# FFN1's input norm with the tokens in the partitions, and the plain pairs' down weights laid out by output tile

**Trace summary.** How to read it: one execution, slowest core, us unless ns; L and a number is a source line. 1 busy time by engine, 2 the same in 40 slices (tenths; PEclk the granted TensorE clock), 3 DMA queues, 4 the chain that set the end, 5 groups by cost and what they waited for, 6 DMA issues and landing times. The chain is left out here.

```text
span 569.0 us, 9745 instructions; the slowest of 8 cores (565.3 to 569.0 us)
## 1 busy us (share of the span) xinstructions
PE 549.7 (97%) x4099; PEld 469.9 (83%) x4099; DVE 380.4 (67%) x488; ACT 212.4 (37%) x302; POOL 45.3 (8%) x25
## 2 busy tenths in 40 slices
PE   8999999799999999999999999999999999999976
PEld 7999999799999999999999999985987746533321
DVE  4899987797988889797988986572866473200000
ACT  5836523333424434133424432053723657030000
POOL 0024000000000000000000100050183200000000
PEclk8999999799999999999999999999999999999999
DMA  7953114622324241421324231499995879999996
GB/s 213 317 185 102 38 38 134 199 75 60 133 69 149 75 149 42 145 75 55 139 68 149 75 130 36 130 311 322 318 330 191 264 243 330 341 338 313 333 326 229
DMA packets 31211, 101.99 MB, mean 179 GB/s; under 512 B 3648, under 2 KB 5184, under 8 KB 31168
## 3 DMA queue, kind: packets, MB, share of 16 engines
q1 hardware_dynamic: 30480, 100.82, 54.6%
q10 hardware_dynamic: 688, 0.56, 0.3%
HBM read 100.56 MB, written 0.26 MB: 177 GB/s over the span
## 5 line engine op out<-in xcount | busy, mean ns | idle before, releaser
L646 PE MATMUL ps<-xo_hi,slot_lo 128*128 128x264 f32 x288 | 82.1, 285 | 0.0
L646 PE MATMUL ps<-xo_hi,w_op_b 128*128 128x264 f32 x252 | 72.8, 289 | 2.9 <-DVE hid L1764 2.9
L646 PE MATMUL ps<-xo_lo,w_op_b 128*128 128x264 f32 x252 | 73.0, 290 | 0.0
L1731 DVE SCALAR_TENSOR_TENSOR h<-ps,h 128x528 f32<-128x528 f32 x80 | 56.0, 701 | 23.7 <-PE ps L835 17.4
L646 PE MATMUL ps<-xo_lo,w_op_a 128*128 128x264 f32 x252 | 71.6, 284 | 0.0
L646 PE MATMUL ps<-xo_hi,w_op_a 128*128 128x264 f32 x252 | 71.3, 283 | 0.0
L646 PEld LDWEIGHTS ps<-xo_hi,slot_lo 128*128 128x128 f32 x288 | 54.8, 190 | 0.0
L835 PE MATMUL ps<-hid_lo,down_hi 128*128 128x264 f32 x256 | 51.9, 284 | 0.0
L835 PE MATMUL ps<-hid_hi,slot_lo 128*128 128x264 f32 x256 | 51.9, 284 | 0.0
L835 PE MATMUL ps<-hid_hi,down_hi 128*128 128x264 f32 x256 | 51.6, 283 | 0.0
L1338 ACT ACTIVATE hid_hi<-hid 128x528 fp32r<-128x528 f32 x20 | 12.9, 646 | 103.2 <-PE ps L835 75.3
(11 more groups left out here) (336 smaller groups left out, 1191.0 us busy)
## 6 DMA issues: line engine op xcount, KB each, us to landing
slot<-weights SPq DMA_DIRECT2D x162, 512.0 KB, 10.0
slot<-weights SPq DMA_DIRECT2D x19, 384.0 KB, 17.5
slot<-weights SPq DMA_DIRECT2D x8, 448.0 KB, 4.5
h<-xT SPq DMA_DIRECT2D x8, 264.0 KB, 8.0
slot<-weights SPq DMA_DIRECT2D x5, 256.0 KB, 8.2
m_k<-rot ACTq DMA_DIRECT2D x2, 264.0 KB, 11.1
na_bias<-bias SPq DMA_DIRECT2D x1, 416.0 KB, 9.4
out<-merged SPq DMA_DIRECT2D x1, 256.0 KB, 2.0
```

The costliest lines, as they stand in the source:

```text
L646: mm = nc.tensor.matmul(dst, x, y, start=first and n == 0, stop=last and n == 2)
L1731: stt(two(h[:, m, :]), banks(b), 0.5, two(h[:, m, :]), mul, add).then_inc(h_added, 1)
```

**Starting point.**

| what | value |
|---|---|
| time, median of 3 runs | 573.36 us (572.95 to 574.03) |
| profiled execution, whole | 570.84 us |
| its span on the slowest core (core 3) | 569.0 us |
| spans of the eight cores | 565.3 to 569.0 us |
| TensorE busy in core 3 | 549.7 us (97%) |
| VectorE / ScalarE / GpSimd busy in core 3 | 380.4 / 212.4 / 45.3 us |
| TensorE waiting in core 3, longest kind | 5.5 us for weights in the last stage, 2.9 us for VectorE once |

**Reference program.**

```python
def rmsnorm(x, g):
    y = xf * lax.rsqrt(jnp.mean(xf * xf, axis=-1, keepdims=True) + EPS)
    return (y * g.astype(jnp.float32)).astype(x.dtype)

def swiglu(x, w_gate, w_up, w_down):
    return (jax.nn.silu(x @ w_gate) * (x @ w_up)) @ w_down

h = h + 0.5 * swiglu(rmsnorm(h, ffn1_norm[l]), ffn1_w_gate[l], ffn1_w_up[l], ffn1_w_down[l])
```

**Modification.** First, the norm. The sums of squares are made with the tokens in the partitions: six products with `sq_sum[:, 88c:88c+88]` as the stationary operand and two columns of `ones` as the moving one leave an 88x12 tile in PSUM, of which each sum stands in two columns. Root and reciprocal are taken of this tile. VectorE then writes `diagonals` (88x528), six 88x88 diagonal matrices side by side with the reciprocals on them, made from the identity `eye`, which comes with the constants (`load_c`). Seven input tiles into g1 (`RSTD_AT = 7`), TensorE multiplies `ones` (88x128) with them in two products of 264 columns, the new job n2, and ScalarE copies the result out of PSUM to `rstd`. u1 waits for that copy.

Second, the down weights of the plain pairs. Piece dk now holds, for output tiles 2k and 2k+1, the 128x128 blocks of all four hidden tiles. `piece_list` says accordingly that dk is last used by job d1.(2k+1), and the products of a job wait for the splits of their own piece.

```diff
+RSTD_AT = 7
+CHUNK = 88
 PLAIN_BANKS = {"g0": (0, 1), "u0": (2, 3), "n1": (4, 5), "n2": (4, 5), "g1": (6, 7), "u1": (4, 5),
...
-        pieces += [(n, PIECE, f"d{PLAIN - 1}.7" if n[0] == "d" else n)]
+        pieces += [(n, PIECE, f"d{PLAIN - 1}.{2 * int(n[1:]) + 1}" if n[0] == "d" else n)]
...
             def square_sums():
                 pe.wait_ge(ev("x_sq_summed"), 1)
-                for a in range(2):
-                    mm = nc.tensor.matmul(banks(PLAIN_BANKS["n1"])[:, a, :], ones[:], sq_sum[:, a * HALF:(a + 1) * HALF],
+                for c in range(T // CHUNK):
+                    mm = nc.tensor.matmul(x_sums[:, 2 * c:2 * c + 2], sq_sum[:, CHUNK * c:CHUNK * (c + 1)], ones[:, 0:2],
                                           start=True, stop=True)
                 end(mm)
+            def spread_rstd():
+                pe.wait_ge(ev("x_sq_summed"), 2)
+                for a in range(2):
+                    mm = nc.tensor.matmul(banks(PLAIN_BANKS["n2"])[:, a, :], ones[0:CHUNK, :],
+                                          diagonals[:, a * HALF:(a + 1) * HALF], start=True, stop=True)
+                end(mm)
...
                 if name == "u1":
-                    pe.wait_ge(ev("rms_read"), 1)
+                    pe.wait_ge(rstd_ready, 1)
...
+                    if name == "g1" and k == RSTD_AT:
+                        spread_rstd()
...
-                        w = weight(f"d{i}", m)[0 if hi else 1]
+                        w = weight(f"d{m // 2}", 2 * PLAIN * (m % 2) + i)[0 if hi else 1]
...
-                split_done(pe, "d1")
                 for m in range(AHEAD):
+                    split_done(pe, f"d{m // 2}")
...
                         pe.wait_ge(hid_split, 2 * PLAIN)
-                        split_done(pe, "d3")
+                    split_done(pe, f"d{m // 2}")
...
             def root_of_squares():
                 job(act, "n1")
-                nc.scalar.activation(two(rms[:]), banks(PLAIN_BANKS["n1"]), root, bias=eps[:, 0:1], scale=1.0 / D
+                nc.scalar.activation(rstd[0:CHUNK, 0:2 * T // CHUNK], x_sums, root, bias=eps[0:CHUNK, 0:1], scale=1.0 / D
                                      ).then_inc(ev("rms_read"), 1)
+            def rstd_out():
+                job(act, "n2")
+                nc.scalar.activation(two(rstd[:]), banks(PLAIN_BANKS["n2"]), copy).then_inc(rstd_ready, 1)
...
             def reciprocal_of_root():
                 eng.wait_ge(ev("rms_read"), 1)
-                recip(rstd[:], rms[:]).then_inc(rstd_ready, 1)
+                eng.wait_ge(load_c, CONSTS)
+                cols = rstd[0:CHUNK, 0:2 * T // CHUNK]
+                recip(cols, cols).then_inc(sq_added, 1)
+                added[0] += 1
+                eng.wait_ge(sq_added, added[0])
+                tt(diagonals[:].rearrange("p (n c) -> p n c", c=CHUNK),
+                   eye[0:CHUNK, 0:CHUNK].unsqueeze(1).broadcast_to([CHUNK, T // CHUNK, CHUNK]),
+                   rstd[0:CHUNK, 0:2 * T // CHUNK:2].unsqueeze(2).broadcast_to([CHUNK, T // CHUNK, CHUNK]), mul
+                   ).then_inc(ev("x_sq_summed"), 1)
...
+    for k in range(2 * PLAIN):
+        piece[f"d{k}"] = np.concatenate([rows(down, i)[:, P * m:P * m + P] for m in (2 * k, 2 * k + 1)
+                                         for i in range(2 * PLAIN)], 1)
```

More of the change, by code:

```diff
@@ L91 @@
 BANK_OF = {"a": {1: 0, 7: 0, 2: 1, 5: 1, 3: 1, 6: 2, 4: 2}, "b": {1: 3, 7: 3, 2: 4, 5: 4, 3: 4, 6: 5, 4: 5}}
-PLAIN_BANKS = {"g0": (0, 1), "u0": (2, 3), "n1": (4, 5), "g1": (6, 7), "u1": (4, 5),
+PLAIN_BANKS = {"g0": (0, 1), "u0": (2, 3), "n1": (4, 5), "n2": (4, 5), "g1": (6, 7), "u1": (4, 5),
                "g2": (0, 1), "u2": (2, 3), "g3": (6, 7), "u3": (4, 5)}
@@ L107, in job_list @@
 def job_list():
-    jobs = [(n, None) for n in ("g0", "u0", "n1", "g1", "u1")]
+    jobs = [(n, None) for n in ("g0", "u0", "n1") + (("n2", "g1") if RSTD_AT < DK else ("g1", "n2")) + ("u1",)]
     jobs += [(n, None) for n in ("g2", "u2", "g3", "u3")]
@@ L282, in build @@
         rms = at("rms", hid_hi_at + 8 * SPLIT + TILE, [P, T])
+        diagonals = at("diagonals", hid_hi_at + 8 * SPLIT + TILE, [CHUNK, T])
         rstd_at = take(TILE)
@@ L448, in build @@
         ps = ctx.enter_context(nc.psum_tensor("ps", [P, 8, 512], F32))
+        x_sums = ps[0:CHUNK, PLAIN_BANKS["n1"][0], 0:2 * T // CHUNK]
         load_x = [sem(f"load_x{m}") for m in range(DK)]
@@ L763, in square_sums @@
                 pe.wait_ge(ev("x_sq_summed"), 1)
-                for a in range(2):
-                    mm = nc.tensor.matmul(banks(PLAIN_BANKS["n1"])[:, a, :], ones[:], sq_sum[:, a * HALF:(a + 1) * HALF],
+                for c in range(T // CHUNK):
+                    mm = nc.tensor.matmul(x_sums[:, 2 * c:2 * c + 2], sq_sum[:, CHUNK * c:CHUNK * (c + 1)], ones[:, 0:2],
                                           start=True, stop=True)
                 end(mm)
+            def spread_rstd():
[4 more added lines that the diff above has]
+                end(mm)
             begin("n1")
+            begin("n2")
             def plain(name):
@@ L783, in plain @@
                         square_sums()
+                    if name == "g1" and k == RSTD_AT:
+                        spread_rstd()
                     mm = three_passes(banks(PLAIN_BANKS[name]), weight(name, k), x_tile(k), k == 0, k == DK - 1)
                 end(mm)
+                if name == "g1" and RSTD_AT == DK:
+                    spread_rstd()
             def pair1(parts, block):
@@ L1382, in _ @@
             root_of_squares()
+            rstd_out()
             plain_silu(0)
@@ L1702, in reciprocal_of_root, with rstd_spread @@
                 eng.wait_ge(ev("rms_read"), 1)
-                recip(rstd[:], rms[:]).then_inc(rstd_ready, 1)
+                eng.wait_ge(load_c, CONSTS)
[7 more added lines that the diff above has]
+                   ).then_inc(ev("x_sq_summed"), 1)
+            def rstd_spread():
                 eng.wait_ge(rstd_ready, 1)
@@ L1838, in _ @@
             reciprocal_of_root()
+            rstd_spread()
             normed(0)
```

**Forecast.** TensorE, busy nearly throughout, in the slowest cores 3 and 6, with a stall near 100 us. Core sums -3.45 and -3.0, 0.5 given back for the tail: slowest span down 2.6; 573.36 - 2.6 = 570.8 us, range 568.9 to 572.8.

**Effect.** Change in run time: -0.31%.

The changed kernel takes 571.84 us (median of 20 runs), the kernel before 573.12 us beside it; the ratio is 0.9969, 95% interval 0.9957 to 0.9981, a gain of 1.8 us (1.1 to 2.5). In a later batch the ratio was 0.9961 (0.9946 to 0.9977), a gain of 2.2 us. Forecast were 570.8 us and a gain of 2.6. The profiled execution took 574.34 us in all, 4.0 beyond its slowest span.

The account below looks back on a forecast made before the run.

Parts of the forecast that it names:

- The early release: Down-weight slots freed earlier, so g6 and g7 land before VectorE asks: -4.15 us in core 3, -3.1 in core 6, 0 in core 0.
- The wait and the lower clock behind it: TensorE's 2.9 us wait for VectorE near 100 us, then 3.5 us (core 3) or 1.75 us (core 6) at lower clock.
- the 0.7 us for the second pair: TensorE's wait for VectorE's `pair1_lo` at line 1721, forecast to vanish: -0.7 us in every core, bounds -0.7 and 0.
- VectorE's relief: VectorE's 3.45 us reciprocal becomes about 0.26 + 0.69 us, taking away the `pair1_lo` wait: -0.7 us in every core.
- The norm on TensorE: Small sums, diagonal products and copy before u1 make g2 start later: +1.4 us in core 3, +0.8 in cores 6 and 0.
- The rival of the clock: TensorE idles 1.9 us before the diagonals in core 6; the clock falls, costing 1.75 to 3.5 us: 572.5 to 574.3; chance 0.14.
- the likeliest one: The forecast case itself, with its bounds 569.0 to 572.0 us; chance 0.65, all of it faster.
- The clock under 1 between 28 and 40 us: Sign of being wrong: a granted clock under 1 in that stretch, around the new wait ahead of u1.
- VectorE stays late: Rival: VectorE's earlier start only goes to waiting for GpSimd's 6.16 us product, so the `pair1_lo` wait stays: 571.5 us; chance 0.08.
- another core bounds the timed runs: Rival: the unprofiled runs' slowest core has at most a 1.6 us wait, so the gain is 1.1 us: 572.3 us; chance 0.09.
- The tail, 0.5 us: From line 847 to the end, a core that comes later waits less for weights: 0.5 us given back, bounds 0 and 1.4.
- The base of the sum: The profiled execution of the kernel before, 570.84 us in all against a median of 573.36; the gain was taken as the same.

**Why the prediction was right or wrong.**

- **The early release: right.** The wait and the lower clock behind it are gone in every core, and the release alone makes the difference between 0.9988 and 0.9948. The stretch from g2 to line 869 became shorter by 1.0, 5.2 and 4.15 us in cores 0, 3 and 6; forecast, with the 0.7 us for the second pair, were 0.7, 4.85 and 3.8. The counterpart of line 1741 begins between 95.4 and 96.8 us in seven cores and at 98.2 in core 5.
- **VectorE's relief: right that the 0.7 us wait goes**, in all cores, but part of the credit is TensorE's lateness: with the old norm and an early root 0.4 us of the wait stay, and the time is lower all the same.
- **The norm on TensorE: right where g2's piece is early, wrong where it is late. This is the step that failed.** Core 3 had +1.4 forecast and got 36.17 - 34.75 = 1.42 us, in part by luck: the forecast had TensorE come last, at 28.45, but the sums took 0.89 us in place of 1.0, and the products with the diagonals started at 28.36, 2.27 us after the split of g2, some 0.2 after TensorE was ready. "Core 0 is like core 6: +0.8" became +2.2, core 6 itself got -0.07, as its root came at 27.33 us where the forecast took 28.30, and core 5, which I had not treated apart, got +3.4, with 1.98 us of wait and 1.65 us of clock in it. I had the chain root, reciprocal, diagonals, but took the root's start of core 6 as that core's own; it was the arrival of g2's piece in ScalarE's queue, which can fall on any core. The slowest core was to reach line 869 at 366.9 - 3.0 = 363.9 us; it did at 364.5 and, in the second profile of the changed kernel, at 364.9. That is 0.6 to 1.0 us, about the difference between the gain forecast and the gains measured (0.4 to 0.8).
- **The rival of the clock, given 0.14, is what happened in those cores**, at its price (1.65 us against 1.75 to 3.5). It did not turn the result, since its price stayed under the 2.6 us from which on it would have. It was no separate case, but a part of the likeliest one. The clock under 1 between 28 and 40 us had been named as a sign of being wrong, and the spans lie within 2.9 us, not within 2.
- **VectorE stays late; another core bounds the timed runs: not seen.** The wait for the second pair went, and the slowest span fell by 2.3 us in the timed executions too.
- **The tail, 0.5 us: too small, as far as the profiles tell.** From the last down stage of FFN1 to the end the four profiles with the long wait have 202.8, 204.9, 204.1 and 203.6 us on average, the two of the changed kernel 205.3 and 205.1. That is some 1.4 us, the forecast's upper bound. The reason given (a core that comes later waits less) has no run behind it: a shift of all cores put in on purpose arrived whole by the timed spans. How much of the gap between 2.6 us and the measured gain is this term and how much the new wait stays open.
- The base of the sum was a favourable execution. Most of the sum took only differences from it; a sum of its stretches against the median would have been 2 us off.

**What to carry to other kernels.**

When one buffer holds a slice for every output tile, all buffers come free at the last tile, and the next loads leave in one burst; lay the data out so that each serves some tiles completely, and release as they end. Before a slow operation is rebuilt on another engine, look at what stands ahead of its operands in the queues: here a root of 0.7 us waited behind the arrival of weights that it didn't need, and swapping two calls took 1.2 to 1.7 us from the slowest core's span, more than the new norm gave. Take a second profile of the kernel before, when the argument is about a stretch whose length depends on memory.

**What the hardware showed that I had not expected.**

The lower clock doesn't follow from the length of an idle stretch alone. In the second profile of the kernel before, core 5 stood still for 3.42 us, and its next products start 0.12 us apart at once, as before the wait:

```profile
104.50 0.39 PE L646 MATMUL ps<-xo_hi,w_op_b 128*128 128x264 f32 x1 [3.42 <-DVE hid L1764]
104.72 0.29 PE L646 MATMUL ps<-xo_lo,w_op_b 128*128 128x264 f32 x1
104.84 0.28 PE L646 MATMUL ps<-xo_hi,w_sum_lo_b 128*128 128x264 f32 x1
```

Its clock is 1.00 from 95 to 120 us, while cores 0, 2 and 6 of the same execution, with waits of 3.1 to 3.3 us, have 0.93. In the second profile of the changed kernel a wait of 1.5 us in core 6 was followed by the lower clock:

```profile
29.35 1.16 PE L782 MATMUL ps<-diagonals,ones 88*128 88x264 f32 x4 [1.51 <-DVE diagonals L1735]
30.15 0.64 PE L662 MATMUL ps<-x_hi,first_hi 128*128 128x264 f32 x2
```

And in the run with the norm alone cores 1 and 7 both waited 1.8 us at this place, the first with a clock of 1.00 from 25 to 40 us, the second with 0.89:

```profile
25.00:40.00 15.00, 13.24 (x103) 1.00 0.69 226
...
25.00:40.00 15.00, 13.23 (x92) 0.89 0.69 215
```

The Trainium skill, TensorE: Matmul & The Clock Gate, section on the HAM clock gate, says that the number of products which the same kernel makes at the lower clock at its start differs from run to run. These runs show such a difference behind a stall, and between cores of one execution. The length of the wait by itself, on which my rival's weighing rested, doesn't decide it in these traces.

In the last stage, from 480 to 540 us and with a DMA share of 0.98 to 1.03, the cores of the changed kernel draw 311 to 343 GB/s. The Trainium skill, HBM Reference, section on the specifications, has two cores share one stack's bandwidth, with about 358 GB/s each when both stream; the measured rates lie 4 to 13% below. Whether a late partner core is what made the fastest cores of the kernel before 0.9 us faster was not tried.
